# Expert matrices of a sparse block: eight neighbouring rows a partition, column halves interleaved in fours

### Which function is being tuned?

```python
def _moe(h, router_w, router_b, w1, b1, w2, b2):
    logits = (h @ router_w + router_b).astype(jnp.float32)
    top_val, top_idx = lax.top_k(logits, TOP_K)
    gate = jax.nn.softmax(top_val, axis=-1)
    comb = jnp.sum(jax.nn.one_hot(top_idx, N_EXPERTS, dtype=jnp.float32) * gate[..., None],
                   axis=-2).astype(h.dtype)
    out = jnp.zeros_like(h)
    for e in range(N_EXPERTS):
        gu = h @ w1[e] + b1[e]                      # w1[e]: 1024 x 2048
        g_lin, up = jnp.split(gu, 2, axis=-1)
        g_lin = jnp.minimum(g_lin, SWIGLU_LIMIT)
        up = jnp.clip(up, -SWIGLU_LIMIT, SWIGLU_LIMIT)
        act = (up + 1.0) * (g_lin * jax.nn.sigmoid(SWIGLU_ALPHA * g_lin))
        out = out + comb[..., e:e + 1] * (act @ w2[e] + b2[e])   # w2[e]: 1024 x 1024
    return out

def reference(...):
    ...
        x = x + (g_pool * y_pool + g_attn * y_attn) @ w_out[i]
        h2 = _rmsnorm(x, norm2_g[i])
        x = x + _moe(h2, router_w[i], router_b[i], exp_w1[i], exp_b1[i], exp_w2[i], exp_b2[i])
    ...
```

### Which lines change?

Partition p now holds rows 8p to 8p+7 of w1 and of w2. The loads are of four units (32 KB in a row of memory), of three units (24 KB: units 5 to 7 of an odd expert) and of one unit (8 KB: step 4 of an odd expert). Contraction step k must pair with row 8p+k, so the gathered tokens' columns have to lie the same way: the half q of a row is now the columns 8j+4q to 8j+4q+3, which the matmuls of the gather and of w1 read with a strided moving operand. Biases are loaded as whole rows and cut in the same way. The waits are of the same pieces as the loads.

```diff
--- before.py
+++ after.py
@@ -176,7 +176,9 @@
         square_dump = cut(7744, D)
 
 
-        b1_rows = cut(4096, 2 * HALF).rearrange("p (g n) -> p g n", g=2)
+        b1_whole = cut(2048, 2 * D)
+        b1_rows = b1_whole.rearrange("p (g j c) -> p g j c", g=2, c=8)[:, :, :, 0:4]
+        b1_view = b1_parts[:, :, :].rearrange("p g (j c) -> p g j c", c=4)
         xg_rows = cut(0, HALF)
         xgT = cut(512, KD * SLOT).rearrange("p (c q j) -> p c q j", q=2, j=SLOT)
         sel = cut(1024, NT * SLOT).rearrange("p (t j) -> p t j", t=NT)
@@ -280,26 +282,25 @@
 
         block = ctx.enter_context(nc.Block())
 
-        w1_v = exp_w1[0].rearrange("e (q p c) n -> e q p c n", q=2, c=4)
-        w2_v = exp_w2[0].rearrange("e (q p c) n -> e q p (c n)", q=2, c=4)
+        w1_v = exp_w1[0].rearrange("e (p c) n -> e p c n", c=KD)
+        w2_v = exp_w2[0].rearrange("e (p c) n -> e p (c n)", c=KF)
 
         @block.sync
         def _(sp):
-            def load_rows(e, u):
-                q, c = divmod(u, 4)
-                sp.dma_start(ring[:, u:u + 2, :], w1_v[e, q, :, c:c + 2, :]).then_inc(ring_in[u], 16)
-
-            def load_odd_rows(e, u):
-                q, c = divmod(u, 4)
-                sp.dma_start(stream[:, u:u + 2, :], w1_v[e, q, :, c:c + 2, :]).then_inc(odd_in[u], 16)
+            def load_four(e, u):
+                sp.dma_start(ring[:, u:u + 4, :], w1_v[e, :, u:u + 4, :]).then_inc(ring_in[u], 16)
+
+            def load_odd_four(e):
+                sp.dma_start(stream[:, :, :], w1_v[e, :, 0:4, :]).then_inc(odd_in[0], 16)
+
+            def load_last_three(e):
+                sp.dma_start(ring[:, 5:8, :], w1_v[e, :, 5:8, :]).then_inc(ring_in[5], 16)
 
             def load_row(e, u, dst, into):
-                q, c = divmod(u, 4)
-                sp.dma_start(dst, w1_v[e, q, :, c, :]).then_inc(into, 16)
-
-            def load_down(e, u):
-                sp.dma_start(ring[:, u:u + 2, :].rearrange("p a f -> p (a f)"), w2_v[e, (u - KD) // 2])\
-                    .then_inc(ring_in[u], 16)
+                sp.dma_start(dst, w1_v[e, :, u, :]).then_inc(into, 16)
+
+            def load_down(e):
+                sp.dma_start(ring[:, KD:NRING, :].rearrange("p a f -> p (a f)"), w2_v[e]).then_inc(ring_in[KD], 16)
 
             for t in range(NT):
                 sp.dma_start(x_sb[:, t, :], x_d[0, t * P:(t + 1) * P, :]).then_inc(x_in[t], 16)
@@ -339,48 +340,45 @@
             wo_v = w_out[0].rearrange("(k p) n -> p k n", p=P)
             for i in range(2):
                 sp.dma_start(wout_sb[:, 4 * i:4 * i + 4, :], wo_v[:, 4 * i:4 * i + 4, :]).then_inc(wout_in[i], 16)
-            for u in (0, 2):
-                load_rows(0, u)
-            sp.wait_ge(*done("pe", "yp3"))
-            load_odd_rows(1, 0)
+            load_four(0, 0)
             sp.wait_ge(*done("pe", "ya3"))
-            load_odd_rows(1, 2)
+            load_odd_four(1)
             sp.wait_ge(*done("pool", "m3"))
-            for u in (8, 10):
-                load_down(0, u)
-            sp.wait_ge(*done("pe", "wout_low"))
-            load_rows(0, 4)
+            load_down(0)
             sp.wait_ge(*done("pe", "wout3"))
-            load_rows(0, 6)
+            load_four(0, 4)
             sp.wait_ge(*done("pe", "logits1"))
             load_row(1, 4, odd_unit[4], odd_in[4])
 
-            for u in (0, 2):
-                sp.wait_ge(ring_used[u + 1], 1)
-                load_rows(2, u)
-            sp.wait_ge(ring_used[5], 1)
-            load_row(1, 5, ring[:, 5, :], ring_in[5])
-            sp.wait_ge(ring_used[7], 1)
-            load_rows(1, 6)
-            for u in (8, 10):
-                sp.wait_ge(ring_used[u + 1], 1)
-                load_down(1, u)
-            for u in (0, 2):
-                sp.wait_ge(odd_used[u + 1], 1)
-                load_odd_rows(3, u)
-            sp.wait_ge(odd_used[4], 1)
-            load_row(3, 4, odd_unit[4], odd_in[4])
-            for e in (2, 3):
-                sp.wait_ge(ring_used[5], e)
-                if e == 2:
-                    load_rows(2, 4)
-                else:
-                    load_row(3, 5, ring[:, 5, :], ring_in[5])
-                sp.wait_ge(ring_used[7], e)
-                load_rows(e, 6)
-                for u in (8, 10):
-                    sp.wait_ge(ring_used[u + 1], e)
-                    load_down(e, u)
+            def low_even(e, turn):
+                sp.wait_ge(ring_used[3], turn)
+                load_four(e, 0)
+
+            def low_odd(e, turn):
+                sp.wait_ge(odd_used[3], turn)
+                load_odd_four(e)
+                sp.wait_ge(odd_used[4], turn)
+                load_row(e, 4, odd_unit[4], odd_in[4])
+
+            def down(e, turn):
+                sp.wait_ge(ring_used[NRING - 1], turn)
+                load_down(e)
+
+            def high_even(e, turn):
+                sp.wait_ge(ring_used[7], turn)
+                load_four(e, 4)
+                down(e, turn)
+
+            def high_odd(e, turn):
+                sp.wait_ge(ring_used[7], turn)
+                load_last_three(e)
+                down(e, turn)
+
+            low_even(2, 1)
+            high_odd(1, 1)
+            low_odd(3, 1)
+            high_even(2, 2)
+            high_odd(3, 3)
             sp.wait_ge(*done("dve", "pairs"))
             n_pairs = sp.value_load(pairs[0:1, 0:1], min_val=E // 2, max_val=MAXIT // 2)
             e_reg = sp.alloc_register("pair_of_experts")
@@ -391,28 +389,10 @@
                 sp.reg_alu(e_reg, e_reg, 1, ALU.add)
                 e_odd = sp.snap(e_reg, min_val=1, max_val=E - 1)
                 turn, turn_even, turn_odd = sp.snap(j), sp.snap(j * 2), sp.snap(j * 2 + 1)
-
-                for u in (0, 2):
-                    sp.wait_ge(ring_used[u + 1], turn)
-                    load_rows(e_even, u)
-                for u in (4, 6):
-                    sp.wait_ge(ring_used[u + 1], turn_even)
-                    load_rows(e_even, u)
-                for u in (8, 10):
-                    sp.wait_ge(ring_used[u + 1], turn_even)
-                    load_down(e_even, u)
-                for u in (0, 2):
-                    sp.wait_ge(odd_used[u + 1], turn)
-                    load_odd_rows(e_odd, u)
-                sp.wait_ge(odd_used[4], turn)
-                load_row(e_odd, 4, odd_unit[4], odd_in[4])
-                sp.wait_ge(ring_used[5], turn_odd)
-                load_row(e_odd, 5, ring[:, 5, :], ring_in[5])
-                sp.wait_ge(ring_used[7], turn_odd)
-                load_rows(e_odd, 6)
-                for u in (8, 10):
-                    sp.wait_ge(ring_used[u + 1], turn_odd)
-                    load_down(e_odd, u)
+                low_even(e_even, turn)
+                high_even(e_even, turn_even)
+                low_odd(e_odd, turn)
+                high_odd(e_odd, turn_odd)
             pg_v = ple_gate_w[0].rearrange("(q p c) n -> q p c n", q=2, c=4)
             for i in range(2):
                 for u in range(2 * i, 2 * i + 2):
@@ -504,9 +484,9 @@
             pool.wait_ge(*done("pe", "pT"))
             g.dma_start(b2_halves[0], exp_b2[0, :, 0:HALF]).then_inc(b2_in, 16)
             g.dma_start(router_sb[:, :, :], router_w[0].rearrange("(k p) e -> p k e", p=P)).then_inc(router_in, 16)
-            b1_v = exp_b1[0].rearrange("e (g q n) -> q e g n", g=2, q=2)
             for i in range(4):
-                g.dma_start(b1_rows[E * i:E * (i + 1), :, :], b1_v[i % 2]).then_inc(b1_in, 16)
+                first = 4 * (i % 2)
+                g.dma_start(b1_whole[E * i:E * (i + 1), 0:2 * D - first], exp_b1[0, :, first:2 * D]).then_inc(b1_in, 16)
             g.memset(lpad[:, :, E:E + 4], FILL).then_inc(*tell("pool", "lpad"))
             g.memset(pos[:, :, MAXIT:MAXIT + 1], -1.0)
             g.memset(gate[:, :, MAXIT:MAXIT + 1], 0.0).then_inc(*tell("pool", "endcol"))
@@ -632,7 +612,7 @@
                 norm_stats(2, t, square_dump)
                 if t == 0:
                     act.wait_ge(b1_in, 64)
-                    a.activation(b1_parts[:, :, :], b1_rows, ACT.Copy).then_inc(*tell("act", "b1_hi"))
+                    a.activation(b1_view, b1_rows, ACT.Copy).then_inc(*tell("act", "b1_hi"))
             for t in range(NT):
 
                 act.wait_ge(*done("dve", f"nm{t}"))
@@ -642,6 +622,7 @@
                 evacuate(f"ppj{i}", ppj[:, i // 2, (i % 2) * HALF:(i % 2 + 1) * HALF], bank[EMBED_BANK[i]][:, :])\
                     .then_inc(*tell("act", f"ppj{i}"))
 
+            act.wait_ge(*done("dve", "b1_lo"))
             embedded(0)
             act.wait_ge(gathered, 1)
             a.activation(xg_rows, xg_ps, ACT.Copy).then_inc(xg_ready, 1)
@@ -889,7 +870,7 @@
             add_x1(2)
             scale_x1(2)
             dve.wait_ge(*done("act", "b1_hi"))
-            v.tensor_tensor(b1_parts[DH:P, :, :], b1_rows[DH:P, :, :], b1_parts[DH:P, :, :].bitcast(f32), ALU.subtract)\
+            v.tensor_tensor(b1_view[DH:P], b1_rows[DH:P], b1_view[DH:P].bitcast(f32), ALU.subtract)\
```

(20 more changed lines are left out.)

### What does the profiler show before the change?

One profiled execution on the slowest core, in us unless ns is written; L12 is line 12 of the kernel. 1 busy time (PEld: TensorE's weight loads), 2 busy tenths in 40 slices (PEclk: granted clock), 3 DMA queues, 4 the chain that ended last, 5 costly groups with the idle time before them and its releaser, 6 DMA issues.

```text
span 1158.7 us, 13053 instructions
## 1 busy us (share of the span) xinstructions
PE 1091.0 (94%) x5345; PEld 486.7 (42%) x5345; DVE 265.3 (23%) x549; ACT 175.6 (15%) x283; POOL 40.8 (4%) x56
## 2 busy tenths in 40 slices
PE   8999999999999999999999999999999999999986
PEld 8999854333333332333333333333333333333345
DVE  4745123111112111111111211111111111111144
ACT  4546202100001000000000000000000000000044
POOL 0160020000000000000000000000000000000000
PEclk9999999899999999999999999999999999999998
DMA  8654877799999999999999999999999999999960
GB/s 267 207 168 173 341 261 307 284 428 360 430 427 428 427 429 428 428 428 430 426 428 428 429 426 428 429 428 428 429 428 427 428 430 426 428 428 428 426 293 37
DMA packets 51709, 437.63 MB, mean 378 GB/s; under 512 B 5212, under 2 KB 21096, under 8 KB 24808
## 3 DMA queue, kind: packets, MB, share of 16 engines
q1 hardware_dynamic: 50696, 434.18, 90.4%
q0 software_dynamic: 992, 3.15, 0.8%
HBM read 436.27 MB, written 1.05 MB: 377 GB/s over the span
## 4 chain that ended last, share of the span: by engine, by line
DMA 52%; PE 44%; DVE 1%; ACT 1%; issue 1%; SPq 0%; DVEq 0%; ACTq 0%
DMA ring<-in_exp_w 52%; PE bank L1372 18%; PE bank L1088 7%; PE bank L1410 5%; PE bank L1238 2%; PE bank L1440 2%; PE bank L1312 1%; PE bank L1338 1%; PE bank L1206 1%; PE bank L1217 1%; PE bank L1319 1%; PE bank L1122 1%; DMA gain<-in_norm_g 1%; PE bank L1279 1%; PE bank L1395 0%
## 5 line engine op out<-in xcount | busy, mean ns | idle before, releaser
L1372 PE MATMUL bank<-ring,work 128*64 128x512 f32 x1408 | 324.9, 611 | 45.1 <-DMA ring<-in_exp_w 45.1
L1410 PE MATMUL bank<-ring,work 128*64 128x512 f32 x1024 | 228.5, 599 | 6.4 <-ACT work L662 6.4
L1372 PEld LDWEIGHTS bank<-ring,work 128*64 128x64 f32 x1408 | 99.3, 140 | 259.9 <-issue 180.8
L654 ACT ACTIVATE work<-work 128x512 f32<-128x512 f32 x32 | 20.2, 630 | 763.2 <-DVE work L963 763.2
L1410 PEld LDWEIGHTS bank<-ring,work 128*64 128x64 f32 x1024 | 71.1, 138 | 141.9 <-issue 129.3
L1372 PE MATMUL bank<-stream,work 128*64 128x512 f32 x512 | 113.4, 595 | 0.0
L938 DVE COPY work<-bank 128x512 f32<-128x512 f32 x32 | 22.1, 692 | 308.1 <-PE bank L1410 308.1
L1088 PE MATMUL bank<-parts 128*128 128x256 f32 x672 | 81.6, 283 | 0.0
L1088 PEld LDWEIGHTS bank<-parts 128*128 128x128 f32 x672 | 80.8, 192 | 0.7 <-issue 0.7
L959 DVE CAST pick<-half_ident 128x128 fp32r (+1 forms) x32 | 7.3, 227 | 312.0 <-PE bank L1372 312.0
L1372 PEld LDWEIGHTS bank<-stream,work 128*64 128x64 f32 x512 | 35.3, 136 | 69.9 <-issue 66.3
(11 more groups left out here) (207 smaller groups left out, 677.3 us busy)
## 6 DMA issues: line engine op xcount, KB each, us to landing
ring<-in_exp_w SPq DMA_DIRECT2D x144, 2048.0 KB, 23.2
stream<-in_exp_w SPq DMA_DIRECT2D x32, 2048.0 KB, 27.6
work<-in_exp_w SPq DMA_DIRECT2D x16, 1024.0 KB, 32.2
ring<-in_exp_w SPq DMA_DIRECT2D x16, 1024.0 KB, 25.0
stream<-in_w_in SPq DMA_DIRECT2D x15, 1024.0 KB, 6.1
ring<-in_w_out SPq DMA_DIRECT2D x2, 2048.0 KB, 10.2
stream<-in_ple_gate_w SPq DMA_DIRECT2D x2, 2048.0 KB, 24.6
stream<-in_w_branch_pool SPq DMA_DIRECT2D x1, 2048.0 KB, 8.9
```

Source lines behind the costliest of these rows:

```text
L654: a.activation(sigm, lin, ACT.Sigmoid, scale=1.702).then_inc(sig_ready, 1)
L1372: last = mm(ps[q * SLOT:(q + 1) * SLOT, :], xgT[:, k % 4, k // 4, :], rows[:, n * HALF:(n + 1) * HALF], start=False, stop=(k == KD - 1), s ...
L1410: last = mm(y_ps[q * SLOT:(q + 1) * SLOT, :], actT[:, k % 4, k // 4, :], w2u[:, k % 2, q * HALF:(q + 1) * HALF], start=(k == 0), stop=(k = ...
```

### How long did it take before?

| | before |
|---|---|
| median of three runs | 1158.8 us (1157.7 to 1162.99) |
| the profiled execution, its own time | 1160.38 us |
| its span in the trace | 1158.7 us |
| mean granted clock of TensorE | 0.985 |
| TensorE matmul busy | 1091.0 us (94%) |
| VectorE, ScalarE, GpSimd busy | 265.3, 175.6, 40.8 us |
| DMA queue of SyncE, share of the 16 engines | 90.4% |
| chain that ended last | DMA 52%, PE 44% |
| TensorE waiting for ring loads, before the w1 matmuls | 45.1 us |
| packets, bytes | 51709, 437.63 MB |

### What happened to the run time?

| | before | after |
|---|---|---|
| median of four runs | 1159.65 us (1157.7 to 1162.99) | 1169.07 us (1167.98 to 1169.98) |
| span in the trace | 1158.7 us | 1166.7 us |
| mean granted clock of TensorE | 0.985 | 0.983 |
| DMA queue of SyncE, share of 16 engines | 90.4% | 88.7% |

The account below looks back on a forecast made before the run. From about 290 us on the experts were taken as bound by the transfers: 7.4 us less from fewer loads, 5.3 more from coarser pieces, 2.1 less in sum, 1156.7 us. Predicted 1156.5 us, range 1147 to 1165.

Parts of the forecast that it names:

- The experts are bound by the transfers; a saved load or packet is worth 0.09 us or 11 ns: From about 290 us on transfers set the pace; three fewer loads, 0.09 us each, save about 0.27 us per expert.
- The gain is over some 27.5 experts, 7.4 us: Over some 27.5 transfer-bound experts, the saving of about 0.27 us each adds up to 7.4 us.
- Coarser release of w2 in the start: 3.5 us: w2 units released at the end of an expert's w2 matmuls, 279.2 us, not half at 275.7: queue restarts 3.5 us later.
- the 1164 us that it named as the way to the other side: Long runs give nothing, or strided reads push matmuls beyond 29.4 us; only coarser waits remain; slower had chance 0.20.
- Strided moving operands at their old pace: Matmuls reading strided moving operands keep their pace; even 2 us more per expert would fit under the transfers.
- 1.8 us more at the last expert: After the last w1 rows land, TensorE has three row steps left instead of two, which took 3.65 us: 1.8 us more.
- The release of four units costs nothing in the steady state: Releasing four units instead of two costs nothing in the steady state, as the queue then holds over 10 us of work.

### Why was the prediction wrong?

The forecast was 1156.5 us with a range of 1147 to 1165; the time is 1169.07 us beside 1159.65 before (ratio 1.0074, 1.0049 to 1.0099). The main cause is a step that the forecast did not have: at the start, the new 4 MB weight loads of 32 KB runs travel beside the small loads of GpSimd, and the 128 KB router matrix took 23.6 us to land instead of 14.4. TensorE stood still for 6.2 us, ran on at half clock, and began the experts 9.9 us late. When the loads of that moment alone got their earlier time and their 16 KB runs back, with all the rest of the change in place, the router matrix took 15.8 us, the experts began at 190.47 us, and the kernel took 1157.62 us, ratio 0.9991 (0.998 to 1.0002). That edit is worth 0.8%, about the whole loss.

**The experts are bound by the transfers; a saved load or packet is worth 0.09 us or 11 ns: right.** From the request for expert 3's w2 to the landing of expert 30's high rows, 27 experts took 797.3 us before and 790.6 us after: 0.25 us per expert, where 0.27 had been worked out from a difference of 0.09 us between neighbouring periods. 24 runs fewer per engine and expert make that 0.246 / 24 = 10 ns each. By the packet counts of the two profiles it is 27, with a short one per load, so a load has nine packets per engine and not eight, and one costs 9 ns. The Trainium skill (DMA: Bandwidth & Descriptors, Bandwidth) gives about 10.5 ns a packet as the floor of a transfer of 4 KB; the 9 to 10 ns here are near it, but they are a difference between loads of megabytes, and no run shows that it is the same cost. Whether it is the packets or the three loads fewer that count was not separated.

**The gain is over some 27.5 experts, 7.4 us: nearly right.** It was 6.6 us over 27.

**Coarser release of w2 in the start: 3.5 us: right, but not all.** Up to expert 3 TensorE sets the pace, and a later release delays SyncE's next load. From the start of expert 1's w1 to the request for expert 3's w2 it took 49.4 us before and 54.3 after, 4.95 more: 3.4 by the release of all four w2 units at once, and 1.5 by expert 2, where TensorE waited 1.2 us for its four high units, which are asked for and land as one.

**The start before the first expert: the step that failed.** The forecast's sum has no term for the kernel ahead of the first expert, and gives no reason for that; the 1164 us that it named as the way to the other side has none either. It looked at what the moved loads would do to the expert units' queue, not at who else shares the DMA engines at that moment. In the kernel after, the DMA engines were idle between 135 and 148 us and then had 8 MB in flight beside the small loads. The first point below is what cost the time there; the second came to light when the first was mended alone:

- The long loads. With the same 8 MB at the same moments in 16 KB runs the router matrix landed after 15.6 us instead of 23.6. In the kernel before, 2 MB moved 13 us later left it at 14.4 us and the time at a ratio of 0.9999. With w2 of expert 0 alone in long runs it was 19.2 us, and 15.8 with nothing changed but these runs. So it is not the bytes ahead but the form of the loads.
- The late bytes, for the last small load. With short runs but 8 MB still in flight, the bias rows of w1, which stand behind the router matrix and were doubled to 1 MB by the change, landed at 181.4 us, and the experts began at 196.45 us (one run, 1165.96 us). With the first half early again as well, they were there at 176 us and cost nothing. In the kernel before with 2 MB moved later, where the bias rows are 0.5 MB, they were there at 176.5 us too, so the doubling may have its part in the 181.4. The first explanation tried, that 2 MB more ahead of it delay the router matrix, was refuted by both runs named under the first point.

The price was then raised by TensorE's clock: it stood at full speed while the engine stood still, and after the pause the granted clock was 0.50 up to about 184 us, and 16 router matmuls and 8 others took 9.6 us instead of 5.2. With the 5.6 us by which they started later this makes the 9.9.

**Strided moving operands at their old pace: right.** With the new layout and strides but the old pieces the kernel took 1160.02 us beside 1160.0, ratio 1.000, and 64 records of w1 took 13.88 us in both. The Trainium skill (SBUF — State Buffer, Door 1: The DMA port swizzle) tells of lines of 16 bytes inside which a stride is free, four f32; the operands here read whole groups of four, and the trace agrees.

**1.8 us more at the last expert: near in size, by another path.** The forecast had TensorE wait for expert 31's last rows and do three row steps after them instead of two. The kernel measured did not wait for them at all: it waited for expert 30's high rows and worked without a pause from there on. From the landing of expert 30's high rows to the end of expert 31's w1: 33.15 us before, 35.7 after, 2.6 more. The four row steps behind that wait took 8.78 us, at a granted clock of 0.81, where they take 7.1 at full clock. In the kernel with the start loads mended the forecast's path was there: TensorE waited for the last rows, three row steps took 5.37 us where two had taken 3.65, and the same stretch was 1105.44 - 1070.82 = 34.6 us, 1.5 more.

**The release of four units costs nothing in the steady state: right once the steady state is reached.** A ring load took 21.1 us in the median from issue to landing, twice what 4 MB need at 431 GB/s, so other loads were queued ahead of it for about half of that time. The kernel with the first four experts in the old pieces and the loop in the new ones took 1157.77 us, ratio 0.9974 (0.9964 to 0.9985). A gap in the queue showed at the first coarse release, a DMA share of 0.89 for 5 us.

The sum: 7.1 us later at expert 1, 4.95 more by the coarse pieces up to expert 3, 6.6 back, 2.6 at the end, 8.0 us, which is 1166.7 - 1158.7 of the spans. The forecast's 3.5 + 1.8 - 7.4 lacked mainly the 7.1. This 7.1 is 9.94 less 2.86 of luck: at the first expert's w2 the clock fell to 0.50 in the traced run of before and stayed at 1.00 in that of after. Why is open; between runs that are alike in this the difference would be about 10.9 us (an estimate from these numbers), and the medians, 9.4 us apart, lie between the two.

### What carries over to other kernels?

When a load is made larger or moved, look at every small load on another queue that is in flight with it, and at who waits for that: two 4 MB loads of 32 KB runs in one queue delayed a 128 KB matrix in another by 8 us, and the gain of 0.25 us per expert needed 27 experts to give 6.6 us back. Make pieces coarse where the queue is deep and keep them fine where it runs dry, at the start. Here a difference of 0.09 us between two neighbouring periods of a trace gave the price of a load within a tenth (0.27 us forecast per expert, 0.25 measured).

### What did the runs show of the hardware?

- A load of 128-byte rows beside SyncE's loads: 14.4 to 15.8 us to landing with 16 KB runs (6 or 8 MB), 19.2 us with 2 MB in 16 KB and 4 MB in 32 KB runs, 23.6 us with 8 MB in 32 KB runs.
- HBM to SBUF ran at 428 GB/s in the steady state with runs of 8 and 16 KB, and at 431 with 8, 24 and 32 KB.
- A load of SyncE over 128 partitions counts as 144 packets in the profile, 128 runs and 16 short ones, for runs from 16 to 32 KB alike.
- TensorE's moving operand in groups of four f32 with every second group left out: 13.88 us for 64 records of 512 columns, as without a gap.
